# Taking 44 identity products out of the merged solves and attention of a hybrid block

## The edit

The entries of `BUSY` for the kinds `nu`, `u`, `kx`, `T` and `zy` go. With them go 2 products ahead of each of the 4 `nu`, 5 `u` and 5 `kx` steps and 1 ahead of each of the 8 `T` steps and 8 of the `zy` steps, 44 in all. The 28 ahead of `u0_1` and the 4 ahead of `qg_0` stay.

```diff
-BUSY = {"u0_1": 28, "qg_0": 4, "nu": 2, "u": 2, "kx": 2, "T": 1, "zy": 1}
+BUSY = {"u0_1": 28, "qg_0": 4}
```

## The program it belongs to

```python
for l in range(DEPTH):
    p = h @ w_in[l]
    ya = sparse_indexed_attention(p[..., :A_COLS], ...)   # top-k of keys by an indexer, 8 heads
    yb = rwkv7_time_mix(p[..., A_COLS:], ...)             # state recurrence, 8 heads of 64
    mix = jnp.concatenate([ya, yb], axis=-1) @ w_out[l]
    h = layer_norm(ALPHA * h + mix, ln1_g[l], ln1_b[l])
    ffn = conv_ffn(h, w_ffn_up[l], conv_w[l], conv_b[l], w_ffn_down[l])
    h = layer_norm(ALPHA * h + ffn, ln2_g[l], ln2_b[l])
```

```python
def step(S, inp):
    r_t, w_t, k_t, v_t, av_t, bv_t = inp
    sa = jnp.einsum('bhvk,bhk->bhv', S, av_t)
    S = S * w_t[:, :, None, :] + sa[..., None] * bv_t[:, :, None, :] + v_t[..., None] * k_t[:, :, None, :]
    return S, jnp.einsum('bhvk,bhk->bhv', S, r_t)
```

## Baseline

| | |
|---|---|
| time, median of 2 runs | 393.0 us (392.55 to 393.44) |
| the profiled execution: time | 392.19 us |
| its span on the slowest core, core 4 | 390.5 us |
| spans of the 8 cores | 378.8 to 390.5 us |
| mean granted TensorE clock, by core | 0.941 to 0.966 |
| busy share of TensorE, VectorE, ScalarE, GpSimd (core 4) | 83%, 52%, 32%, 23% |
| identity products (line 1510), records and busy time | 152, 26.7 us |
| their share of the chain that ended last | 4% |

### Its profile

One profiled execution on the slowest core, in us unless ns is written; L12 is line 12 of the kernel. 1 busy time (PEld: TensorE's weight loads), 2 busy tenths in 40 slices (PEclk: granted clock), 3 DMA queues, 4 the chain that ended last, 5 costly groups with the idle time before them and its releaser, 6 DMA issues.

```text
span 390.5 us, 7283 instructions; the slowest of 8 cores (378.8 to 390.5 us)
## 1 busy us (share of the span) xinstructions
PE 322.3 (83%) x3033; PEld 225.9 (58%) x3033; DVE 203.6 (52%) x355; ACT 125.8 (32%) x224; POOL 91.7 (23%) x141
## 2 busy tenths in 40 slices
PE   0237989689999939999589999999939999999980
PEld 0227639278998929688468888887312334354320
DVE  2987009799967987699346265352350040213005
ACT  1572224579963110660142552334000131111010
POOL 5771313055686100788100000000010000000001
PEclk9999999899999988999658999899987999999997
DMA  7779891102220004129700008702899999999200
GB/s 207 193 200 266 215 216 26 30 1 55 55 54 2 0 2 58 54 82 311 276 11 3 4 2 243 246 3 76 290 320 326 326 328 322 325 334 335 86 0 27
DMA packets 37700, 57.69 MB, mean 148 GB/s; under 512 B 11838, under 2 KB 24275, under 8 KB 37669
## 3 DMA queue, kind: packets, MB, share of 16 engines
q1 hardware_dynamic: 37381, 56.19, 47.5%
q10 hardware_dynamic: 288, 1.05, 1.0%
HBM read 56.42 MB, written 0.80 MB: 147 GB/s over the span
## 4 chain that ended last, share of the span: by engine, by line
PE 43%; issue 30%; DVE 12%; POOL 10%; ACT 2%; DMA 2%; POOLq 0%; DVEq 0%; ACTq 0%
PE slot L1490 28%; PE slot L1510 4%; PE slot L1571 4%; PE slot L1604 3%; POOL Tp L744 3%; PE slot L1658 3%; POOL h_tok L701 2%; POOL Xi L748 2%; POOL mv L690 2%; DMA xin<-x_rows 2%; POOL X L748 1%; PE slot L1702 1%; DVE kiT L1177 1%; DVE SC L1198 1%; PE slot L1837 1%
## 5 line engine op out<-in xcount | busy, mean ns | idle before, releaser
L690 POOL TENSOR_TENSOR mv<-mv,mhalf 128x1 f32<-128x1 f32 (+2 forms) x7 | 9.7, 1380 | 202.0 <-DVE mv L1084 202.0
L1490 PE MATMUL slot<-hT_hi,w_hi 128*128 128x264 f32 x176 | 52.6, 299 | 3.6 <-issue 2.3
L1490 PE MATMUL slot<-hT_lo,w_hi 128*128 128x264 f32 x176 | 51.4, 292 | 0.0
L1490 PE MATMUL slot<-hT_hi,w_lo 128*128 128x264 f32 x176 | 51.4, 292 | 0.0
L1490 PEld LDWEIGHTS slot<-hT_hi,w_hi 128*128 128x128 f32 x176 | 34.7, 197 | 6.0 <-issue 3.4
L1490 PEld LDWEIGHTS slot<-hT_lo,w_hi 128*128 128x128 f32 x176 | 34.7, 197 | 0.0
L1490 PEld LDWEIGHTS slot<-hT_hi,w_lo 128*128 128x128 f32 x176 | 34.6, 197 | 0.0
L487 POOL TENSOR_TENSOR w_lo<-w_raw,w_hi 128x1024 fp32r<-128x1024 f32 x10 | 24.7, 2467 | 31.4 <-ACT w_hi L814 31.4
L1528 PE MATMUL slot<-ident,h_tok 128*128 128x128 f32 (+1 forms) x32 | 7.2, 405 | 23.8 <-POOL h_tok L701 23.8
L1510 PE MATMUL slot<-ident 128*128 128x128 f32 x152 | 26.7, 308 | 0.0
L1455 DVE TENSOR_TENSOR tap_terms<-slot,parT 128x512 f32<-128x512 f32 (+1 forms) x6 | 3.6, 642 | 37.2 <-PE slot L1907 37.2
(11 more groups left out here) (316 smaller groups left out, 742.6 us busy)
## 6 DMA issues: line engine op xcount, KB each, us to landing
w_raw<-w_in SPq DMA_DIRECT2D x10, 512.0 KB, 6.4
raw_keys<-w_ffn_up SPq DMA_DIRECT2D x9, 512.0 KB, 9.9
raw_keys<-w_ffn_up SPq DMA_DIRECT2D x9, 384.0 KB, 12.3
raw_parts<-w_ffn_up SPq DMA_DIRECT2D x6, 512.0 KB, 19.6
raw_pairs<-w_ffn_up SPq DMA_DIRECT2D x6, 512.0 KB, 9.5
raw_parts<-w_ffn_down SPq DMA_DIRECT2D x6, 512.0 KB, 16.3
raw_pairs<-w_ffn_down SPq DMA_DIRECT2D x5, 512.0 KB, 14.1
w_win<-w_in SPq DMA_DIRECT2D x4, 512.0 KB, 5.5
```

The source lines that it names most:

```text
L690: pool.tensor_tensor(mv[0:r, k, 3:4], mv[0:r, k, 2:3], mhalf[0:r, :], ALU.pow).then_inc(s("rstd"), 1)
L1490: last = pe.matmul(dst, a, b, start=n == 0, stop=n == len(pairs) - 1)
```

## A guess before measuring

The prediction took TensorE to bound the merged stage, busy for 39.24 of 40.40 us from 207.7 to 248.1 us. It summed 393.0 - 14.8 + 5 + 1 to about 384 us, with a range of 374 to 399 us.

## On the chip

The kernel now needs 1.1% more time.

| | before | after |
|---|---|---|
| time, median us | 393.44 (389.82 to 417.48, 23 runs) | 395.77 (392.75 to 412.71, 24 runs) |
| time after / time before | | 1.0114, 95% interval 1.0084 to 1.0143 |
| span of the profiled execution, us | 390.5 (core 4) | 391.7 (core 7) |
| mean granted clock, by core | 0.941 to 0.966 | 0.903 to 0.945 |
| TensorE records, busy us (slowest core) | 3033, 322.3 | 2945, 317.9 |

The kernel became slower by 1.1%, with 88 records (44 products) less to run. Executions in which one die ran slower than the other are left out of the ratio and of every comparison here, which leaves 390.6 us for the kernel before beside the first four experiments and 391.0 and 391.6 us beside the last two.

What follows compares the result with a forecast made beforehand.

Steps and rivals of the forecast that it cites:

- TensorE bounds the stage, and the products on its chain are 14.8 us: Merged stage, 189 to 268 us of core 4: TensorE the bound, removed products' pieces on the last-ending chain 14.8 us.
- About 5 us of new waits take their place: Steps whose input is still being copied out of PSUM: 0.2 us of wait at some 25 places, 5 us.
- 1 to 2 us for a clock that rises a little later: Granted clock in the merged stage: a slightly later rise costs 1 to 2 us.
- The strongest way to the other side: the thinner work keeps the half clock, 402 us: Two thirds of the stretch to 248.1 us at half clock, 19 us more: 402 us; slower by over 2%, chance 0.21.
- All that follows moves with the stage's end: Behind the merged stage: everything, the load of the up weights too, should move with the stage's end.

Runs made afterwards that it cites:

- the first four experiments: Kernel before with all 44 products out and 4, 7 or 11 put back, or only those 11 out: 395.0-398.6, 397.4-398.8, 388.6-394.3, 404.2-405.3 us.
- the last two: Kernel before with all 44 products shrunk to a corner of the array, ratio 1.0565; kernel with only the eleven, these shrunk likewise, ratio 1.0199.

## Looking back

### Why the prediction was wrong

The main cause first. The 44 identity products did two things, and their removal undid both. They took TensorE's time, and they kept its granted clock up through the second half of the merged stage (late: over 33 us behind the first solve). Without them the half clock in that half went from 0.4 to 26.8 us (mean of eight cores), and the stage, from the first solve to the output projection, took 75.4 us before and 75.4 us after in the profiled executions. All that was saved there was paid back. What stood ahead of the steps mattered by how much of the array it filled, not as time: with all 44 products in place but shrunk from 128x128 weights to 64x32 and 32x32, TensorE was idle for 4.2 us in the stage (4.3 before), and yet the late half clock was 37.4 us and the kernel took 412.5 us, 5.7% more than before.

Point by point:

- *TensorE bounds the stage, and the products on its chain are 14.8 us.* This held. On one core the first part of the stage, up to the values of the third head, fell from 46.9 to 40.2 us with the products out, of which an early half clock that was 3.2 us shorter is some 1.2 us (an estimate). And with all but eleven products out, where the clock held, the stage took 70.6 us.
- *About 5 us of new waits take their place.* Right in kind, a little large: TensorE's idle time in the stage rose from 4.3 to 7.6 us, 3.3 us. The two terms leave 11.5 us of gain at an unchanged clock, a figure by subtraction. At 0.37 to 0.39 us each (below), the 24.1 us that half clock grew by on balance make 8.9 to 9.4 us of it; some 2 us are not accounted for, and the 14.8 us, added up on one core and partly at the half clock, may be that much too large.
- *1 to 2 us for a clock that rises a little later.* This is the step that failed, and with it the direction. The early half clock did not get longer (11.4 to 9.1 us); a new fall came, 45 to 49 us behind the first solve on every core, and on seven of eight it lasted past the end of the stage. On one core it cost the 6.4 us by which its second part grew, from 31.1 to 37.5 us, on top of what the missing products should have saved there.
- *The strongest way to the other side: the thinner work keeps the half clock, 402 us.* The mechanism was right in kind, and slower by over 2% had a chance of 0.21; the measured 1.1% lies within 2%. It was put in the wrong place, as an early half clock that goes on, and priced as if all of TensorE's work doubled. In the kernel that keeps only eleven of the products, shrinking these brought 26.5 us more of half clock and cost 9.7 us, 0.37 us for each; doubled work would be 0.5. At the half clock the pieces took less than twice as long: twenty value products 1.30 us against 0.81, a 64x64 product 0.32 us against 0.22, its weight load 0.22 us against 0.13; and waits for other engines do not grow with them.
- *All that follows moves with the stage's end.* Not quite. The half clock reached over the end on seven of eight cores, and the rest of the kernel took 122.5 us in place of 120.5.

A rule about idle time would have misled here as well. The Trainium skill, "TensorE: Matmul & The Clock Gate", section "What's actually happening", says that the gate follows "how busy the PE has been recently". By the profile's busy share that is not what these traces show: the clock stayed at 0.50 while TensorE was busy for 28.37 of 30.20 us, and in two kernels that differ only in the size of eleven products it fell in one and held in the other with the same busy time just ahead, 4.20 of 4.20 us. The measurement decides. The same page of the Trainium skill, section "Part 3: Packing small matmuls — row/col tiling", says that with fewer than 128 rows or columns most of the array sits idle. The traces have no row for that; they show that the products of the solves are 32x32 and 64x64, and that under them the clock fell once the 128x128 products were gone. Rows and columns were shrunk together, so which of them counts is open.

That the place matters was shown from both sides. With only the eleven products around the third and fourth pair's solves left, the late half clock was 1.1 us. With only the other 33 left it was 13.9 us, and the kernel took 404.2 to 405.3 us, slower than with none; in the profiled one of these executions by a single core, for the mean of the cores' spans was 388.8 us against 387.5 with none. So most of the 33 are not needed for the late clock; whether they shorten the early half clock (16.6 us without them, 11.4 with all) and which set is the cheapest was not looked for.

Open: what ends the early half clock, which lasted 0 to 21 us with full products or none ahead of the steps, and whether the eleven alone beat all 44. The two runs with the eleven, 388.6 and 394.3 us, lie on either side of the 390.6 us of the kernel before.

### What to carry to other kernels

Filler products on TensorE are not waste because they stand on the critical chain: read the granted clock of the stretch behind them before taking them out, and price a fall by the length for which it lasts. Where the real work is small tiles, a busy share of 100% is no sign that the clock will hold; here filler held it at full size and near the small solves, and neither shrunk nor elsewhere (sizes in between were not tried). To take filler out, do it by groups and look at the clock of all eight cores, since the slowest core sets the time.

### What the runs showed of the hardware

- The granted clock can be 0.50 for some 30 us under an engine that is busy for 94% of it (28.37 of 30.20 us), and it can fall while TensorE is busy without a break (4.20 of 4.20 us, then 0.50).
- Products of 128 columns take nearly the same time with weights of 128x128 as with 64x32 or 32x32 (four records 0.71 and 0.62 us at the full clock; 24.23 us of busy time in 25.00 us with either set), but the clock afterwards is not the same.
- After the change TensorE paused for 1.0 to 2.4 us inside u_3, a solve step of the third pair, between products that wait for nothing; the kernel before had no such pause there. It is in the profile as "issue", and its cause was not found. With all 44 products small, and on seven cores with the eleven small, the clock fell without it, so it isn't needed for a fall. With seven full products put back at idle places, two cores had it (0.9 and 1.3 us) and kept the clock, so it isn't enough for one either.
